# Rounded input of the matmuls stored in another order of its 16 chunks

## Chip, core and metric

One core of one Trainium2 chip. The metric is the device time of one execution in microseconds. Before: 3144.48 us, the median of 3 runs (3143.91 to 3145.55).

## What is computed

Two blocks one after the other on 256 tokens of width 2048; the first puts 16 learned tokens ahead (272 tokens). The first block has two layers: latent attention (16 heads), then a gated linear recurrence (RG-LRU with a causal convolution), each followed by a SwiGLU of width 5632. The second block has two layers of four kinds of attention side by side (dilated, stick-breaking, block-sparse, forgetting), with a gated output projection. Nearly all the arithmetic is products of this kind, with an RMS norm ahead:

```
h = h + mix(rms_norm(h, norm_mix[layer]))
h = h + swiglu(rms_norm(h, norm_ffn[layer]), ffn_w_gu[layer], ffn_w_down[layer])
def swiglu(h, w_gu, w_down):
    g, u = jnp.split(h @ w_gu, 2, axis=-1)
    return (jax.nn.silu(g) * u) @ w_down
```

Everything is float32.

## The kernel before

Features lie on the partitions: the hidden state h is [128, 16 chunks, 272 tokens], chunk k holding features 128 k to 128 k + 127. To keep float32 precision with matmuls on rounded numbers (fp32r), each operand is split into a rounded upper part and the rounded rest, and a product is three matmuls: w_hi x_hi, w_hi x_lo, w_lo x_hi. The input of every product with 2048 features is the tile x_hl, [128, 2, 16, 272] of 4-byte numbers: x_hi and x_lo are its two halves. A chunk is 272 x 4 = 1088 bytes of each partition, 4 x 256 + 64. h, 16 x 1088 = 17408 = 68 x 256 bytes, is allocated ahead of it.

Weights come by DMA on SP's queue in slots of 8 chunks of 256 columns (1 MB) into raw (four buffers). ScalarE rounds a slot into w_hi (L1123, L1130), VectorE makes w_lo = raw - w_hi (L1650, L1656), in two buffers each. A chunk of a slot is 1024 bytes of a partition.

TensorE uses a slot in use_slot (L634 to 665): for each of its 8 chunks k, for each of 2 output halves m of 128 rows, the three matmuls, so six per chunk and 48 per slot. turn (L674) does four slots: two column slots with chunks 0 to 7, then the same two with chunks 8 to 15; turns (L694) repeats this in a loop. The moving operand is a chunk of x, 272 columns in the first block's first layer and LRU input, 256 elsewhere. In the second half of an LRU turn (L918) it is columns 16 to 271 of the chunk, 64 bytes further. In FFN 1 (joint, L656 and L657) the two matmuls with w_hi are one of 512 columns over x_hi and x_lo together, followed by one of 256. In two slots of each unit of the second block (values=True) the roles are exchanged: 256 or 264 weight columns move and 128 columns of x are the stationary operand. The down projections of the FFNs read another tile, hid_hl, and the second block's output projection takes chunks 0 to 3 from head_hl, whose chunks are 1024 bytes. The latent projection (three_passes, L732) reads c_hi and c_lo, chunks of 1088 bytes, and goes on to another chunk after every three matmuls.

x_hl is written in these places. One chunk at a time: ScalarE L1204 (scaled_upper) and VectorE L1752 and L1786 (the rest, from h and the norm's gain). Two chunks at a time: split, ScalarE L1158 and VectorE L1704, from the recurrence's and the second block's results; split_ahead (L1154, L1698) does the same into head_hl. One chunk at a time from PSUM in the attention loop: ScalarE L1295 and VectorE L1875, with a chunk number that holds the loop's register r, through chunk_at:

```
def chunk_at(t, c):
    return t[:, c, :] if isinstance(c, int) else t[:, bass.ds(c, 1), :].rearrange("p o t -> p (o t)")
```

The order of work is written out by hand on each engine, with counting semaphores; DVE and ACT place the rounding of slots and the writing of results between each other in a fixed order.

Of the kernel before, what the change touches and what calls it, by code (L numbers as in the profile page):

```python
# [13 lines left out]
F32 = mybir.dt.float32  # L14
# [8 lines left out]
META = 16  # L23
# [106 lines left out]
def build(nc, xT, vecs, tables, wf, mla_w_in, mla_w_uq, mla_w_ukv, mla_w_o, lru_w_in, lru_y_gates,  # L130
# [3 lines left out]
    with ExitStack() as ctx:  # L134
# [237 lines left out]
        class Place:  # L372
            def __init__(self, n, p0, p1):
                self.n, self.p = n, (p0, p1)
# [17 lines left out]
        def up_place(f, half):  # L392
            return after(FFN[f], half * (FT + 4))
# [51 lines left out]
        def pieces(n, width, half):  # L445
# [16 lines left out]
            def joint(t, c):  # L462
# [2 lines left out]
            return [(heads[:, :, :, 0:NOPE], joint(hi, nope), joint(lo, nope)),  # L465
                    (heads[:, :, :, NOPE:QK], joint(hi, rope), joint(lo, rope))]

        def chunk_at(t, c):
            return t[:, c, :] if isinstance(c, int) else t[:, bass.ds(c, 1), :].rearrange("p o t -> p (o t)")

# [162 lines left out]
        def _(pe):  # L633
# [40 lines left out]
            def turn(place, rn, rp, kn, a_hi, a_lo, tokens, at_chunk=None, behind=None, values=False,  # L674
                     more=None, ahead=None, value_cols=256, joint=None, in_last=None):

                def target(b, moving):
                    if joint is not None:
                        return ps[:, b, :].rearrange("p (a t) -> p a t", a=2)
                    return bank(b, value_cols if moving else tokens)  # L680

                for i in range(4):
                    x, last = i % 2, i >= 2
                    if not last:
                        pair_wait(x, place.p[x] + rp)
                    moving = values and x == 0
                    use_slot(place.n + i, rn, kn, value_cols if moving else 256, kn * last, a_hi, a_lo,
                             [(target(2 * x + m, moving), slice(P * m, P * m + P)) for m in range(2)],
                             not last, last, moving, at_chunk if x == 0 else in_last if last else None,
                             (more or {}).get(i), ahead, joint)  # L690
                    if behind and i in behind:
                        behind[i]()

            def turns(place, count, kn, a_hi, a_lo, tokens, at_chunk=None, behind=None, add=0, joint=None):  # L694

                turn(place, add, add, kn, a_hi, a_lo, tokens, at_chunk, behind, joint=joint)
                with pe.Fori(1, count) as r:
                    turn(place, r + add, r + add, kn, a_hi, a_lo, tokens, joint=joint)
# [11 lines left out]
                    pe.wait_ge(x_ready, nm.hi0 + k + 1)  # L710
                return at_chunk

            xh, xl = x_hi[:, :, :], x_lo[:, :, :]
            swap = tb("swap")


# [166 lines left out]

            def ffn(f, nm, tokens):
                for half in range(2):
                    turns(up_place(f, half), FT, 8, x_hi[:, :, 0:tokens], x_lo[:, :, 0:tokens], tokens,
                          normed(nm) if half == 0 else None,
                          {1: lambda: sum_squares(nm, 8, tokens)} if half == 0 else None,
                          joint=x_hl[:, :, :, 0:SEQ] if tokens == SEQ else None)

                    def hidden(k):
                        pe.wait_ge(hid_ready, FT * (2 * f + half) + k // 2 + 1)
                    turns(down_place(f, half), 4, 11, hid_hi[:, :, 0:tokens], hid_lo[:, :, 0:tokens], tokens, hidden,
                          joint=hid_hl[:, :, :, 0:SEQ] if tokens == SEQ else None)
# [4 lines left out]
            def lru_turn(r, at_chunk=None):  # L899
                turn(LRU, LRT * r, LRT * r, 8, xh, xl, T, at_chunk,  # L900
                     {1: lambda: sum_squares(N_MIX1, 8, T)} if at_chunk else None)

                def gates(x):

                    n = LRU.n + 6 + x
                    if x or not isinstance(r, int):
                        pe.wait_ge(sig_made, 2 * x + 4 * r)
                    for c in range(2):
                        pe.wait_ge(xc_ready, 2 * x + c + 1 + 4 * r)
                        for g in range(2):  # L910
                            at = slice(W8 + P * (2 * c + g), W8 + P * (2 * c + g + 1))
                            hi, lo = w_hi[:, n % 2, at], w_lo[:, n % 2, at]
                            for i, (w, a) in enumerate(((hi, xc_hi), (hi, xc_lo), (lo, xc_hi))):
                                mm = pe.matmul(bank(4 + 2 * c + g), w, a[:, 2 * x + c, :], start=i == 0, stop=i == 2)  # L914
                                if x and c == g == i == 0:
                                    mm.then_inc(y_read, 1)
                    return mm
                turn(after(LRU, 1), LRT * r, LRT * r, 8, x_hi[:, :, META:T], x_lo[:, :, META:T], SEQ,  # L918
                     more={2: lambda: gates(0), 3: lambda: gates(1)})

            lru_turn(0, normed(N_MIX1))
# [3 lines left out]
            def split_pairs(count):  # L925
# [1 line left out]
                    if k % 2 == 0:  # L927
                        pe.wait_ge(sp_ready, count + k // 2 + 1)
                return at_chunk
            scan_hi, scan_lo = x_hi[:, :, 0:SEQ], x_lo[:, :, 0:SEQ]  # L930
            for half in range(2):
                for i in range(4):
                    if half == 0:
# [9 lines left out]
            ffn(1, N_FFN1, SEQ)  # L943


            xh2, xl2 = x_hi[:, :, 0:SEQ], x_lo[:, :, 0:SEQ]
            for layer in range(2):
                def scores2(u):
                    m, is_normed, _ = unit_kind(u)
# [165 lines left out]
        def _(act):  # L1115
# [39 lines left out]

            def split(src, blocks, tokens):
                for b in blocks:
                    act.activation(x_hi[:, 2 * b:2 * b + 2, 0:tokens], src[:, 2 * b:2 * b + 2, :], ACT.Copy).then_inc(sp_hi, 1)  # L1158

            def start(place, width, rn=0):  # L1160
                for i in range(2):
# [39 lines left out]
            def scaled_upper(nm, chunks, gain, tokens):  # L1201

                for c in chunks:
                    act.activation(x_hi[:, c, 0:tokens], h[:, c, T - tokens:T], ACT.Copy, scale=gain(c)).then_inc(xhi_made, 1)  # L1204

            def mix_gain(c):
                return vc("norm_mix", c)
# [84 lines left out]
            def pair_result(hs, r, banks=(0, 1)):  # L1292
                for x in range(2):
                    act.wait_ge(mo_made, 2 * hs + x + 1 + 4 * r)
                    act.activation(chunk_at(x_hi, 2 * hs + x + 4 * r), ps[:, banks[x], 0:T], ACT.Copy).then_inc(mo_hi, 1)  # L1295

            def values_out(hs, r):
                for x in range(2):
# [347 lines left out]
        def _(dve):  # L1646
# [54 lines left out]
            def split(src, blocks, tokens, count):  # L1701
                for b in blocks:
                    dve.wait_ge(sp_hi, count + b + 1)
                    dve.tensor_tensor(x_lo[:, 2 * b:2 * b + 2, 0:tokens], src[:, 2 * b:2 * b + 2, :],  # L1704
                                      x_hi[:, 2 * b:2 * b + 2, 0:tokens].bitcast(F32), ALU.subtract).then_inc(sp_ready, 1)

            def start(place, width, rn=0):
                for i in range(2):
# [36 lines left out]
            def into_norm(place, width, nm, gain, tokens, begin=0, joint=None):  # L1745

                ro = add_residual(place, tokens, nm, joint=joint)

                def scaled_lower(chunks):
                    for c in chunks:  # L1750
                        dve.wait_ge(xhi_made, nm.hi0 + c + 1)
                        dve.scalar_tensor_tensor(x_lo[:, c, 0:tokens], h[:, c, T - tokens:T], gain(c),  # L1752
                                                 x_hi[:, c, 0:tokens].bitcast(F32), ALU.mult, ALU.subtract).then_inc(x_ready, 1)
                for r in range(begin, 1):
                    turn(place, r, width, ro(r), width)
                with dve.Fori(max(begin, 1), 3) as r:
                    turn(place, r, width, ro(r), width)
                lo(place.n + 2, 3, width)
                lo(place.n + 3, 3, width)
                scaled_lower(range(8))  # L1760
                lo(place.n + 4, 3, W8)
                ro(3)(0)
                lo(place.n + 5, 3, W8)
                ro(3)(1)
                scaled_lower(range(8, 12))
                accumulate(nm, 7, tokens)
                fold(nm, tokens)
                scaled_lower(range(12, 16))
# [14 lines left out]
            def mix_lower(chunks):  # L1783
                for c in chunks:
                    dve.wait_ge(xhi_made, c + 1)
                    dve.scalar_tensor_tensor(x_lo[:, c, :], h[:, c, :], vc("norm_mix", c), x_hi[:, c, :].bitcast(F32),  # L1786
                                             ALU.mult, ALU.subtract).then_inc(x_ready, 1)

            quarter = W8 // 4
# [81 lines left out]
            def pair_result(hs, r, banks=(0, 1)):  # L1871
                for x in range(2):
                    k = 2 * hs + x + 4 * r
                    dve.wait_ge(mo_hi, k + 1)
                    dve.tensor_tensor(chunk_at(x_lo, k), ps[:, banks[x], 0:T], chunk_at(x_hi, k).bitcast(F32),  # L1875
                                      ALU.subtract).then_inc(mo_ready, 1)

            def pair_step(hs, r, widths=(4 * UQ, W8), behind_copy=None):
# [558 lines left out]
```

## Time and profile before

| | |
|---|---|
| median of 3 runs | 3144.48 us |
| the profiled execution's own time | 3144.48 us |
| its span, first to last instruction | 3142.7 us |
| TensorE busy | 3131.5 us |
| TensorE weight loads busy | 3011.1 us |
| VectorE busy | 1897.6 us |
| ScalarE busy | 1623.2 us |
| DMA | 551.02 MB, mean 175 GB/s |
| TensorE's share of the chain that ended last | 96% |

Busy time is the time in which at least one instruction of the engine ran; matmuls overlap each other, so their durations add up to more than it, and the pace of a stretch is read from the distance of starts in the timeline. There, "x2" are two matmuls of one kind one behind the other; a chunk begins with such a pair of w_hi matmuls, and after three matmuls comes the pair of its other output half.

### The profile page before, as it was taken

The numbers are of one execution on the slowest core, as the hardware profiler recorded it, in microseconds if no ns is written. First come the engines' busy times: TensorE is split into PE (matmuls) and PEld (weight loads), VectorE is DVE, ScalarE is ACT, GpSimd is POOL, SyncE is SP. The second block draws the span as 40 slices with busy tenths as digits, with TensorE's granted clock in tenths as the row PEclk, the third lists the DMA queues.
The fourth block names the chain that finished last, engine by engine and source line by source line (L and its number), as shares of the span: only waits on it lengthen the run. The fifth ranks groups of instructions, "written<-read, shape, count | busy, mean of one in ns | idle before, by whom it ended". The sixth has DMA issues, their size and how long they took to land.

```text
span 3142.7 us, 56446 instructions
## 1 busy us (share of the span) xinstructions
PE 3131.5 (100%) x23856; PEld 3011.1 (96%) x23856; DVE 1897.6 (60%) x2088; ACT 1623.2 (52%) x2129; POOL 0.2 (0%) x4
## 2 busy tenths in 40 slices
PE   9999999999999999999999999999999999999999
PEld 9999999999999999998888888889999999999999
DVE  7655555445554577766565565657667666666664
ACT  7654434333334366754443344447556655656663
POOL 0000000000000000000000000000000000000000
PEclk9999999999999999999999999999999999999999
DMA  7335555645556455555565555655556556655654
GB/s 238 120 118 178 175 177 175 193 158 174 174 174 203 155 179 173 177 188 186 189 213 185 165 185 191 212 169 169 174 167 176 167 165 184 176 168 168 174 157 146
DMA packets 530939, 551.02 MB, mean 175 GB/s; under 512 B 15472, under 2 KB 524528, under 8 KB 529648
## 3 DMA queue, kind: packets, MB, share of 16 engines
q1 hardware_dynamic: 530800, 549.00, 56.0%
q8 instruction: 107, 1.75, 0.2%
q14 instruction: 32, 0.26, 0.0%
HBM read 541.56 MB, written 2.10 MB: 173 GB/s over the span
## 4 chain that ended last, share of the span: by engine, by line
PE 96%; ACT 1%; DVE 1%; DMA 0%; issue 0%; SPq 0%; ACTq 0%; DVEq 0%
PE ps L661 64%; PE ps L656 16%; PE ps L657 8%; PE ps L736 2%; PE ps L1095 1%; PE ps L1007 1%; PE ps L804 1%; PE ps L998 1%; PE ps L1015 0%; PE ps L974 0%; PE ps L914 0%; PE ps L809 0%; PE ps L835 0%; ACT w_hi L1123 0%; DMA raw<-mla_w_in_dram 0%
## 5 line engine op out<-in xcount | busy, mean ns | idle before, releaser
L661 PE MATMUL ps<-x_hl,w_hi 128*128 128x256 f32 (+1 forms) x8864 | 1615.5, 284 | 4.1 <-DVE x_hl L1786 1.4
L661 PEld LDWEIGHTS ps<-x_hl,w_hi 128*128 128x128 f32 x8864 | 1370.0, 188 | 12.1 <-issue 4.5
L661 PE MATMUL ps<-x_hl,w_lo 128*128 128x256 f32 (+1 forms) x4432 | 1255.2, 283 | 0.0
L1656 DVE TENSOR_TENSOR w_lo<-raw,w_hi 128x1024 fp32r<-128x1024 f32 (+3 forms) x496 | 650.8, 1313 | 541.8 <-ACT w_hi L1130 541.6
L1130 ACT ACTIVATE w_hi<-raw 128x1024 fp32r<-128x1024 f32 (+3 forms) x496 | 559.4, 1129 | 674.4 <-PE ps L661 478.0
L1650 DVE TENSOR_TENSOR w_lo<-raw,w_hi 128x1024 fp32r<-128x1024 f32 (+2 forms) x496 | 595.1, 1201 | 471.5 <-ACT w_hi L1123 468.2
L661 PEld LDWEIGHTS ps<-x_hl,w_lo 128*128 128x128 f32 x4432 | 833.3, 188 | 0.0
L1123 ACT ACTIVATE w_hi<-raw 128x1024 fp32r<-128x1024 f32 (+2 forms) x496 | 513.1, 1036 | 371.0 <-PE ps L661 276.6
L656 PE MATMUL ps<-x_hl,w_hi 128*128 128x512 f32 x1408 | 493.2, 393 | 0.0
L657 PE MATMUL ps<-x_hl,w_lo 128*128 128x256 f32 x1408 | 396.1, 281 | 0.0
L656 PEld LDWEIGHTS ps<-x_hl,w_hi 128*128 128x128 f32 x1408 | 264.4, 188 | 60.5
L657 PEld LDWEIGHTS ps<-x_hl,w_lo 128*128 128x128 f32 x1408 | 264.9, 188 | 0.0
L661 PE MATMUL ps<-hid_hl,w_hi 128*128 128x272 f32 x1408 | 264.5, 288 | 0.0
L656 PE MATMUL ps<-hid_hl,w_hi 128*128 128x512 f32 x704 | 246.6, 395 | 0.0
L661 PEld LDWEIGHTS ps<-hid_hl,w_hi 128*128 128x128 f32 x1408 | 221.3, 189 | 0.0
L661 PE MATMUL ps<-hid_hl,w_lo 128*128 128x272 f32 x704 | 203.2, 289 | 0.0
L657 PE MATMUL ps<-hid_hl,w_lo 128*128 128x256 f32 x704 | 197.3, 280 | 0.0
L661 PE MATMUL ps<-w_hi,x_hl 128*128 128x256 f32 (+1 forms) x1024 | 184.4, 282 | 0.1
L656 PEld LDWEIGHTS ps<-hid_hl,w_hi 128*128 128x128 f32 x704 | 132.4, 188 | 31.3
L661 PEld LDWEIGHTS ps<-w_hi,x_hl 128*128 128x128 f32 x1024 | 157.1, 188 | 0.2 <-issue 0.2
L661 PE MATMUL ps<-w_lo,x_hl 128*128 128x256 f32 (+1 forms) x512 | 143.8, 281 | 0.0
L657 PEld LDWEIGHTS ps<-hid_hl,w_lo 128*128 128x128 f32 x704 | 132.6, 188 | 0.0
(304 smaller groups left out, 2565.6 us busy)
## 6 DMA issues: line engine op xcount, KB each, us to landing
raw<-ffn_w_gu_dram SPq DMA_DIRECT2D x176, 1024.0 KB, 5.0
raw<-w_in_dram SPq DMA_DIRECT2D x128, 1024.0 KB, 5.5
raw<-ffn_w_down_dram SPq DMA_DIRECT2D x64, 1408.0 KB, 6.6
raw<-w_out_dram SPq DMA_DIRECT2D x32, 1024.0 KB, 5.5
raw<-lru_w_in_dram SPq DMA_DIRECT2D x24, 1024.0 KB, 5.4
raw<-mla_w_o_dram SPq DMA_DIRECT2D x16, 1024.0 KB, 5.7
raw<-lru_w_o_dram SPq DMA_DIRECT2D x16, 1024.0 KB, 5.8
raw<-lru_y_gates_dram SPq DMA_DIRECT2D x8, 1280.0 KB, 5.8
```

The costliest lines, as they stand in the source:

```text
L656: pe.matmul(out, hi[:, k, c], joint[:, :, k0 + k, :], start=first and k == 0, stop=False)
L657: mm = pe.matmul(out[:, 0, :], lo[:, k, c], x_of[0], start=False, stop=last and k == kn - 1)
L661: mm = pe.matmul(out, l, r, start=first and k == 0 and i == 0, stop=last and k == kn - 1 and i == 2)
L736: mm = pe.matmul(out, wt[:, k, at:at + P], x[:, k, :], start=first and k == rows[0] and i == 0, stop=last and k == rows[-1] and i == 2)
L804: return pe.matmul(out(x, i), qn[:, x, q0:q0 + P], kn[:, x, 0:keys], start=start, stop=not start)
L998: mm = pe.transpose(ps[:, 4 + hd, a:a + P], s2[:, hd, a:a + P], tb("ident"))
L1007: pe.matmul(out, v2[:, 0, vh], p2[:, hd, 0:256], start=True, stop=False)
L1095: mm = pe.matmul(bank(2 * x + m, SEQ), w[:, k - 8, P * m:P * m + P], a[:, k, :], start=False, stop=k == KD - 1 and i == 2)
L1123: e = act.activation(h_part, r, ACT.Copy)
L1130: e = act.activation(h_part, r, ACT.Copy)
L1650: e = dve.tensor_tensor(l_part, r, h_part.bitcast(F32), ALU.subtract)
L1656: e = dve.tensor_tensor(l_part, r, h_part.bitcast(F32), ALU.subtract)
```

## The change

Chunk c of x_hi and of x_lo is stored at place 4 (c mod 4) + c div 4 of its 16 places instead of place c. Chunks 0, 1, 2, 3 lie at places 0, 4, 8, 12, chunks 4 to 7 at 1, 5, 9, 13, and so on. Every reader and writer is changed alike: Spread wraps the tile for TensorE's reads, and a pair of chunks 2 b, 2 b + 1 is written with a step of four places. The order in which chunks are written and used stays, as do all waits. In the attention loop chunk 2 hs + x + 4 r is at place_of(2 hs + x) + r. hid_hl, head_hl, c_hi and the weights keep their places.

The diff without its unchanged lines:

```diff
@@ -465,6 +465,22 @@
+        def place_of(c):
+
+            return 4 * (c % 4) + c // 4
+
+        def two_of(b):
+
+            return slice(place_of(2 * b), place_of(2 * b) + 5, 4)
+
+        class Spread:
+
+            def __init__(self, tile):
+                self.tile = tile
+
+            def __getitem__(self, ix):
+                return self.tile[ix[:-2] + (place_of(ix[-2]), ix[-1])]
+
@@ -710,7 +726,7 @@
-            xh, xl = x_hi[:, :, :], x_lo[:, :, :]
+            xh, xl = Spread(x_hi), Spread(x_lo)
@@ -883,10 +899,10 @@
-                    turns(up_place(f, half), FT, 8, x_hi[:, :, 0:tokens], x_lo[:, :, 0:tokens], tokens,
+                    turns(up_place(f, half), FT, 8, Spread(x_hi[:, :, 0:tokens]), Spread(x_lo[:, :, 0:tokens]), tokens,
-                          joint=x_hl[:, :, :, 0:SEQ] if tokens == SEQ else None)
+                          joint=Spread(x_hl[:, :, :, 0:SEQ]) if tokens == SEQ else None)
@@ -915,7 +931,7 @@
-                turn(after(LRU, 1), LRT * r, LRT * r, 8, x_hi[:, :, META:T], x_lo[:, :, META:T], SEQ,
+                turn(after(LRU, 1), LRT * r, LRT * r, 8, Spread(x_hi[:, :, META:T]), Spread(x_lo[:, :, META:T]), SEQ,
@@ -927,7 +943,7 @@
-            scan_hi, scan_lo = x_hi[:, :, 0:SEQ], x_lo[:, :, 0:SEQ]
+            scan_hi, scan_lo = Spread(x_hi[:, :, 0:SEQ]), Spread(x_lo[:, :, 0:SEQ])
@@ -943,7 +959,7 @@
-            xh2, xl2 = x_hi[:, :, 0:SEQ], x_lo[:, :, 0:SEQ]
+            xh2, xl2 = Spread(x_hi[:, :, 0:SEQ]), Spread(x_lo[:, :, 0:SEQ])
@@ -1155,7 +1171,7 @@
-                    act.activation(x_hi[:, 2 * b:2 * b + 2, 0:tokens], src[:, 2 * b:2 * b + 2, :], ACT.Copy).then_inc(sp_hi, 1)
+                    act.activation(x_hi[:, two_of(b), 0:tokens], src[:, 2 * b:2 * b + 2, :], ACT.Copy).then_inc(sp_hi, 1)
@@ -1201,7 +1217,7 @@
-                    act.activation(x_hi[:, c, 0:tokens], h[:, c, T - tokens:T], ACT.Copy, scale=gain(c)).then_inc(xhi_made, 1)
+                    act.activation(x_hi[:, place_of(c), 0:tokens], h[:, c, T - tokens:T], ACT.Copy, scale=gain(c)).then_inc(xhi_made, 1)
@@ -1292,7 +1308,7 @@
-                    act.activation(chunk_at(x_hi, 2 * hs + x + 4 * r), ps[:, banks[x], 0:T], ACT.Copy).then_inc(mo_hi, 1)
+                    act.activation(chunk_at(x_hi, place_of(2 * hs + x) + r), ps[:, banks[x], 0:T], ACT.Copy).then_inc(mo_hi, 1)
@@ -1701,8 +1717,8 @@
-                    dve.tensor_tensor(x_lo[:, 2 * b:2 * b + 2, 0:tokens], src[:, 2 * b:2 * b + 2, :],
-                                      x_hi[:, 2 * b:2 * b + 2, 0:tokens].bitcast(F32), ALU.subtract).then_inc(sp_ready, 1)
+                    dve.tensor_tensor(x_lo[:, two_of(b), 0:tokens], src[:, 2 * b:2 * b + 2, :],
+                                      x_hi[:, two_of(b), 0:tokens].bitcast(F32), ALU.subtract).then_inc(sp_ready, 1)
@@ -1749,8 +1765,8 @@
-                        dve.scalar_tensor_tensor(x_lo[:, c, 0:tokens], h[:, c, T - tokens:T], gain(c),
-                                                 x_hi[:, c, 0:tokens].bitcast(F32), ALU.mult, ALU.subtract).then_inc(x_ready, 1)
+                        dve.scalar_tensor_tensor(x_lo[:, place_of(c), 0:tokens], h[:, c, T - tokens:T], gain(c),
+                                                 x_hi[:, place_of(c), 0:tokens].bitcast(F32), ALU.mult, ALU.subtract).then_inc(x_ready, 1)
@@ -1783,7 +1799,7 @@
-                    dve.scalar_tensor_tensor(x_lo[:, c, :], h[:, c, :], vc("norm_mix", c), x_hi[:, c, :].bitcast(F32),
+                    dve.scalar_tensor_tensor(x_lo[:, place_of(c), :], h[:, c, :], vc("norm_mix", c), x_hi[:, place_of(c), :].bitcast(F32),
@@ -1872,7 +1888,8 @@
-                    dve.tensor_tensor(chunk_at(x_lo, k), ps[:, banks[x], 0:T], chunk_at(x_hi, k).bitcast(F32),
+                    at = place_of(2 * hs + x) + r
+                    dve.tensor_tensor(chunk_at(x_lo, at), ps[:, banks[x], 0:T], chunk_at(x_hi, at).bitcast(F32),
```

## Rows read from the trace of the kernel before

**Rows 1.** The page, parts 1 and 2: busy time of each engine, granted clock
```profile
PE 3131.5 (100%) x23856; PEld 3011.1 (96%) x23856; DVE 1897.6 (60%) x2088; ACT 1623.2 (52%) x2129; POOL 0.2 (0%) x4
...
PEclk9999999999999999999999999999999999999999
```

**Rows 2.** Groups by shape, TensorE: names, shapes, xcount | busy us, mean ns
```profile
L661 PE MATMUL ps<-x_hl,w_hi 128*128 128x256 f32 x4736 | 839.2, 280 | 0.9 <-DVE x_hl L1704 0.7
L661 PE MATMUL ps<-x_hl,w_hi 128*128 128x272 f32 x4128 | 776.5, 288 | 3.3 <-DVE x_hl L1786 1.4 <-DVE w_lo L1650 0.9 <-DVE w_lo L1792 0.7
L661 PE MATMUL ps<-x_hl,w_lo 128*128 128x256 f32 x2368 | 660.4, 279 | 0.0
L661 PE MATMUL ps<-x_hl,w_lo 128*128 128x272 f32 x2064 | 594.8, 288 | 0.0
L656 PE MATMUL ps<-x_hl,w_hi 128*128 128x512 f32 x1408 | 493.2, 393 | 0.0
L657 PE MATMUL ps<-x_hl,w_lo 128*128 128x256 f32 x1408 | 396.1, 281 | 0.0
```

**Rows 3.** Timeline, TensorE, 2288.7 to 2297.3 us (second block): start us, us, what
```profile
2288.76 0.39 PE L661 MATMUL ps<-x_hl,w_hi 128*128 128x256 f32 x2
...
2289.47 0.40 PE L661 MATMUL ps<-x_hl,w_hi 128*128 128x256 f32 x2
...
2290.17 0.40 PE L661 MATMUL ps<-x_hl,w_hi 128*128 128x256 f32 x2
...
2290.88 0.40 PE L661 MATMUL ps<-x_hl,w_hi 128*128 128x256 f32 x2
...
2291.57 0.39 PE L661 MATMUL ps<-x_hl,w_hi 128*128 128x256 f32 x2
...
2294.37 0.39 PE L661 MATMUL ps<-x_hl,w_hi 128*128 128x256 f32 x2
```

**Rows 4.** Timeline, TensorE, 1178.5 to 1180.8 us (an LRU turn's second half)
```profile
1179.32 0.40 PE L661 MATMUL ps<-x_hl,w_hi 128*128 128x256 f32 x2
...
1180.02 0.40 PE L661 MATMUL ps<-x_hl,w_hi 128*128 128x256 f32 x2
...
1180.71 0.28 PE L661 MATMUL ps<-x_hl,w_hi 128*128 128x256 f32 x1
```

**Rows 5.** Chain that ended last, in order of time: start us, us, what
```profile
227.27 93.82 PE ps L661 x750
```

**Rows 6.** Timeline, TensorE, first and last matmul of 1408 (FFN 1, second up loop)
```profile
1762.58 0.39 PE L656 MATMUL ps<-x_hl,w_hi 128*128 128x512 f32 x1
...
2008.87 0.28 PE L657 MATMUL ps<-x_hl,w_lo 128*128 128x256 f32 x1
```

**Rows 7.** Timeline, TensorE, first and last of 83 matmuls (latent projection)
```profile
83.67 0.29 PE L736 MATMUL ps<-c_lo,w_hi 128*128 128x272 f32 x1
...
93.94 0.29 PE L736 MATMUL ps<-c_hi,w_lo 128*128 128x272 f32 x1
```

**Rows 8.** Timeline, TensorE, weights as moving operand: first of 48, and the next slot
```profile
2323.67 0.39 PE L661 MATMUL ps<-w_hi,x_hl 128*128 128x256 f32 x2
...
2329.32 0.41 PE L661 MATMUL ps<-x_hl,w_hi 128*128 128x256 f32 x2
```

**Rows 9.** Timeline, TensorE, head_hl as moving operand: first of 24, and what follows
```profile
2591.97 0.40 PE L661 MATMUL ps<-head_hl,w_hi 128*128 128x256 f32 x2
...
2594.81 0.40 PE L661 MATMUL ps<-x_hl,w_hi 128*128 128x256 f32 x2
```

**Rows 10.** Lines 1154, 1158, 1295: engine op xcount: ns min/median/max, first and last start
```profile
L1154 ACT ACTIVATE head_hl<-yT x4: 614/616/619, 2528.6 to 3031.3; 128x512 fp32r<-128x512 f32 x4
...
L1158 ACT ACTIVATE x_hl<-yT x12: 614/617/632, 2540.8 to 3067.3; 128x512 fp32r<-128x512 f32 x12
...
L1295 ACTq FUSED_REGOPS  x12: 46/48/57, 100.6 to 191.3; - x12
```

**Rows 11.** Waits of TensorE: engine line <- whom: us in total, times, longest
```profile
PE ps L661 <- DVE x_hl L1704: 0.7, 2, 0.5
```

## Prediction

> **What bounds the kernel now.** Read the page first: TensorE is busy for 3131.5 of 3142.7 us with 23856 matmuls, VectorE for 60% and ScalarE for 52% [rows 1]. The granted clock has a 9 in all 40 slices, the highest digit: 2.4 GHz from end to end [rows 1]. Nothing but the pace of the matmuls can move this kernel by more than its few idle microseconds.
>
> So the next question is which matmuls the change touches. The groups by shape give those whose moving operand is x_hl: 4736 + 2368 = 7104 with 256 columns, 4128 + 2064 = 6192 with 272, and 1408 + 1408 = 2816 in pairs of 512 and 256 [rows 2], together 16112. (The mean durations in these rows, 280 to 393 ns, overlap; the pace is the distance between starts.) Another 16 units x 2 slots x 48 = 1536 matmuls have x as the stationary operand.
>
> The third view is the timeline, read for distances. Inside a loop with 256 columns the chunks of six matmuls start 0.71, 0.70, 0.71 and 0.69 us apart, and the four chunks after them take 2.80 us beside 2.81 [rows 3]. So 48 matmuls take 5.61 us, a pace of 116.9 ns where 256 columns at 2.4 GHz are 106.7 ns, and it is not even: the chunk from 2290.88, chunk 7, has 115 ns a matmul, the others 117 to 118. That chunk starts 7 x 1088 bytes into the tile, 192 bytes past a multiple of 256. In the second half of an LRU turn the same chunks are read from column 16 on, 64 bytes further; there chunk 6 has the 0.69 and chunk 5 0.70 [rows 4], and 6 x 1088 + 64 is again 192 bytes past a multiple of 256. So **the start address modulo 256 bytes shows in the pace**, by 2 to 3 ns of 117. Call it the offset: before, it is 0, 64, 128, 192 for four successive chunks, then again 0.
>
> **The change part by part.**
>
> Places. Four places are 4352 bytes = 17 x 256, so after the change the offset of chunk c is 64 (c div 4): four chunks in a row have one offset, then comes the next. In one turn (slots with chunks 0 to 7 twice, then 8 to 15 twice) the offset changes 8 times in 32 chunks instead of 32 times. All 16 places are still used equally often, so every offset has its quarter of the matmuls. If a matmul's time depends on its own offset alone, the sum over the 16112 matmuls is the same: term 0. That shifts of 4352 bytes do nothing is seen in [rows 3]: 2.81 and 2.80 us for four chunks and the four that lie 4352 bytes from them.
>
> What is not excluded is that the time depends on the matmul before, too, or on how its address moves against that of the weights (1024 bytes a chunk, always offset 0). Three rows bound this. (a) The paces as they are: 116.9 ns at 256 columns [rows 3]; 93.82 us / 750 = 125.1 ns at 272 [rows 5]; (2008.87 - 1762.58) / 1407 = 175.0 ns in the pairs [rows 6]. (b) The offset changes twice as often: in the latent projection the chunk changes every 3 matmuls; 82 distances in 93.94 - 83.67 us are 125.2 ns [rows 7]. (c) The offset never changes: with the weights as moving operand it is always 0, and 48 matmuls take 5.65 us, 117.7 ns [rows 8]; with head_hl, 1024 bytes a chunk, 24 take 2.84 us, 118.3 ns (read to 0.01 us, so good to 0.4) [rows 9]. From (b), fewer changes gain: 0.1 ns for one change less in six matmuls, so about -0.1 ns x 16112 = -1.6 us, since the change removes three quarters of them. From (c), a fixed offset costs 0.8 to 1.4 ns at 256 columns; but it is offset 0, whose chunks are at 117 to 118 ns already. I take 0 between them, for each side has one row.
>
> The trace disagrees with the simplest rule for this pace. By the Trainium skill, page "TensorE: Matmul & The Clock Gate", section "Back-to-back issue gap", warm matmuls follow each other every N / 2.4 + 2.5 ns, 109 ns here, with no term for where the operand lies. By it the sum is again 0 and neither rival below can happen; the rows show 115 to 118 ns, and an offset that counts.
>
> x as stationary operand (1536 matmuls): the weight load's address moves in the same way; its pace of 117.7 ns [rows 8] belongs to a cycling offset. Term 0, by the same argument; one nanosecond each way would be 1.5 us.
>
> ScalarE and VectorE writes. The pair split wrote two chunks with a gap of 16 columns and now has a gap of four places. A pair without any gap took 616 ns (head_hl), one with the small gap 617 ns (x_hl) [rows 10]: a step between blocks costs nothing. If the larger one cost something, TensorE waited for this split 0.7 us in all, twice [rows 11]; if each of the two writes behind those waits took twice its time, on both engines, that would be 4 x 0.62 = 2.5 us, the far end. Below, nothing can be gained beyond 0.7 us. The single-chunk writes change their address alone. In the attention loop the address in a register is r instead of 4 r; the 12 register instructions of 48 ns on ScalarE [rows 10] stay, and lie beside matmuls: term 0, at most 0.6 us. No wait, semaphore, DMA or order of use is touched, on SP's queue or elsewhere; nothing becomes late.
>
> **Sum.** The profiled execution took 3144.48 us by its own time, 1.8 us of it outside the span of 3142.7; that is also the median. 3144.48 + 0 = 3144.5 us.
>
> About 0.2%, 6.3 us, is what a measurement of this kernel can tell from no change; spread over 16112 matmuls that is 0.39 ns each.
>
> **Rivals.**
>
> Slower: a standing offset is a slow mode. The quick chunk at offset 192 is quick because the addresses were moving against the weights, and gets no quicker share when four such chunks follow each other; everything then goes at the pace of the two rows with a fixed offset. For it: both fixed rows [rows 8, 9] are above 116.9. Against: both have offset 0, and the chunks at offset 0 are slow in the cycling order too. Price: 7104 x 0.8 = 5.7 us, with head_hl's pace 7104 x 1.4 = 9.9; at 272 columns and in the pairs no fixed row exists; by their smaller spread 0.1 ns x 9008 = 0.9 us. In all 6.6 to 10.8: 3151.1 to 3155.3 us. It decides from a mean loss of 0.39 ns on, which is half of the row's 0.8.
>
> A little faster: every change of offset costs, as (b) has it: -1.6 us, 3142.9 us. That is within what can be told. **Faster by over 0.2%** needs four times that: the loss at a change would have to be 4 ns, or the chunks at offset 192 would have to sink by another 1.6 ns to 113 with the others where they are, because the quick state needs a few matmuls to build up. The timeline does not exclude it; nothing shows it. Price 3136 to 3138 us.
>
> No effect since the placement is no different to the hardware: this is refuted by the offset seen in [rows 3, 4], but gives the same number as the forecast.
>
> **How the numbers follow.** Forecast (own offset alone, with the small gain or loss of up to 0.39 ns): 0.60. Slower rival beyond 6.3 us: 0.25, the larger because two rows point there. Faster beyond 6.3 us: 0.15. The range reaches to 3154 us, most of the slower rival with its bounds, and down to 3138 us, the near end of the faster one. The likeliest is 3144.5 us.
>
> **What would show it.** Right: in the timeline four chunks in a row at 0.70 to 0.71 us, four at 0.69 us or so, their mean again 116.9 ns; 125.1 and 175.0 ns on average in the other two stretches; writes at 617 ns; the clock at 9 throughout. The slower rival: 0.71 us for chunks at every offset. The faster one: a distance of 0.68 us in chunks 12 to 15. Wrong altogether would be a change in hid_hl matmuls, which keep their places, or an idle TensorE.

## The result and the profile after

The changed kernel takes 3155.73 us (median of 7 runs, 3155.06 to 3156.21), the kernel before 3145.06 us beside it on the same chip (7 runs): a ratio of 1.0035, with the interval 1.0026 to 1.0044. That is 10.7 us slower, where no change was forecast, and 1.7 us beyond the upper end of the range.

The page of the changed kernel, busy time of each engine and granted clock, answers to [rows 1]:

```profile
PE 3143.3 (100%) x23856; PEld 3021.2 (96%) x23856; DVE 1899.0 (60%) x2088; ACT 1623.6 (51%) x2129; POOL 0.2 (0%) x4
...
PEclk9999999999999999999999999999999999999999
```

TensorE has grown by 11.8 us of busy time (3131.5 before), the span by 11.7 (3142.7 to 3154.4). The clock is at 2.4 GHz in every slice, TensorE is as full as before, and the other engines moved by 1.4 us at most, beside it. So the same matmuls came at a slower pace.

What the prediction costed at nothing next to them: the split over two chunks and the register instruction, then TensorE's wait for the split, against [rows 10, 11]:

```profile
L1174 ACT ACTIVATE x_hl<-yT x12: 614/617/633, 2550.0 to 3079.0; 128x512 fp32r<-128x512 f32 x12
...
L1311 ACTq FUSED_REGOPS  x12: 55/56/65, 101.2 to 191.9; - x12
```

```profile
PE ps L677 <- DVE x_hl L1720: 0.5, 2, 0.3
```

The split takes 617 ns with a gap of four places as with a gap of 16 columns, TensorE waits 0.5 us for it where it waited 0.7, and the register instruction went from 48 to 56 ns, 12 times, beside matmuls.

Where the 11.7 us came from is read by adding up, over the whole trace, the distances from each matmul's start to the next one's, by moving operand and shape. A program did this from the records; its totals:

| moving operand, columns | before, us | after, us | difference |
|---|---|---|---|
| x_hl, 256 | 862.3 | 867.4 | +5.2 |
| x_hl, 272 | 778.5 | 782.1 | +3.6 |
| x_hl, pairs 512 + 256 | 493.2 | 495.2 | +2.1 |
| weights as moving operand, x_hl stationary in nearly all | 193.4 | 194.1 | +0.7 |
| hid_hl, all its shapes | 510.9 | 510.8 | 0.0 |

The first four make the 11.6 of 11.7 us. All of it lies on matmuls that touch x_hl, whose places changed, and none on hid_hl, whose places did not.

Three stretches show it in single rows. First the timeline of the loop of [rows 3] in the changed kernel. Its 32 chunks of six matmuls are used in four slots of eight: chunks 0 to 7, again 0 to 7, then 8 to 15 twice. The rows are the starts of the second slot's first chunk, then of every fourth one after it (each a change of offset), and of the last two of the 32:

```profile
2299.41 0.41 PE L677 MATMUL ps<-x_hl,w_hi 128*128 128x256 f32 x2
...
2302.29 0.40 PE L677 MATMUL ps<-x_hl,w_hi 128*128 128x256 f32 x2
...
2305.12 0.40 PE L677 MATMUL ps<-x_hl,w_hi 128*128 128x256 f32 x2
...
2307.97 0.40 PE L677 MATMUL ps<-x_hl,w_hi 128*128 128x256 f32 x2
...
2310.80 0.40 PE L677 MATMUL ps<-x_hl,w_hi 128*128 128x256 f32 x2
...
2313.65 0.40 PE L677 MATMUL ps<-x_hl,w_hi 128*128 128x256 f32 x2
...
2315.03 0.39 PE L677 MATMUL ps<-x_hl,w_hi 128*128 128x256 f32 x2
...
2315.71 0.39 PE L677 MATMUL ps<-x_hl,w_hi 128*128 128x256 f32 x2
```

From there on, 24 matmuls at each offset take 2.88 us at offset 0 (120.0 ns each), 2.83 at 64 (117.9), 2.85 at 128 (118.8) and 2.83 at 192 (117.9); before it was 2.80 and 2.81 us for every four chunks. In the last slot offset 128 takes 2.85 again, but offset 192 has 0.68 us a chunk, 113 ns (2315.03 to 2315.71). So the same offset, in the same loop, went at two paces.

Second, the 750 matmuls with 272 columns in the chain that ended last (93.82 us in [rows 5]), and third the 1408 in pairs of [rows 6]:

```profile
227.99 94.20 PE ps L677 x750
```

```profile
1768.67 0.39 PE L672 MATMUL ps<-x_hl,w_hi 128*128 128x512 f32 x1
...
2016.05 0.28 PE L673 MATMUL ps<-x_hl,w_lo 128*128 128x256 f32 x1
```

They are at 94.20 / 750 = 125.6 ns (125.1 before) and 247.38 / 1407 = 175.8 ns (175.0 before). Nothing is late: the distances of over 400 ns, in which TensorE waits, add up to 10.4 us before and 10.5 us after. The 17840 matmuls of the first four lines cost 11.6 us / 17840 = 0.65 ns more each.

### The profile page after: what moved, and what is told of

Read it like the earlier page. It is cut to its first block, busy times and chain, and to the rows that moved or that the text cites. A ratio compares the mean times of both kernels' runs of the same rounds, so it can differ in the third digit from the quotient of the medians.

```text
span 3154.4 us, 56455 instructions
## 1 busy us (share of the span) xinstructions
PE 3143.3 (100%) x23856; PEld 3021.2 (96%) x23856; DVE 1899.0 (60%) x2088; ACT 1623.6 (51%) x2129; POOL 0.2 (0%) x4
## 4 chain that ended last, share of the span: by engine, by line
PE 96%; ACT 1%; DVE 1%; DMA 0%; issue 0%; SPq 0%; ACTq 0%; DVEq 0%
PE ps L677 65%; PE ps L672 16%; PE ps L673 8%; PE ps L752 2%; PE ps L1111 1%; PE ps L1023 1%; PE ps L820 1%; PE ps L1014 0%; PE ps L1031 0%; PE ps L990 0%; PE ps L930 0%; PE ps L825 0%; PE ps L851 0%; ACT w_hi L1139 0%; DMA raw<-mla_w_in_dram 0%
## 5 line engine op out<-in xcount | busy, mean ns | idle before, releaser
L677 PEld LDWEIGHTS ps<-x_hl,w_hi 128*128 128x128 f32 x8864 | 1376.5, 189 | 11.7 <-issue 5.5
```

What stands on the lines that cost most here:

```text
L677: mm = pe.matmul(out, l, r, start=first and k == 0 and i == 0, stop=last and k == kn - 1 and i == 2)
```

## The experiments

**Theories.** A: each relation of the two addresses, that of x_hl and that of the weights, has its own pace when it stands; an order that moves through them goes at another pace, and the quickest standing one may beat both kernels. B: the cost lies in the jumps of 4352 bytes between successive chunks, whatever the offset. C: each matmul's pace hangs on its own offset alone (what the forecast took), so that a standing offset has the pace that it has in the kernel before.

In the tables below, 256, 272 and pairs are totals as in the table above, "loop" is the pace of 96 matmuls in the loop of [rows 3], between two rows of its timeline, which are shown for most kernels; a total stands for nearly 7300, 6192 and 2816 matmuls. A time is that of a single execution where no number of runs is given; seven executions of the kernel before, side by side, lie within 2 us. All twelve kernels do the whole computation.

### Four standing offsets

x_hl gets 1280 bytes a chunk in place of 1088, so that each chunk has the same offset, 0, 64, 128 or 192 bytes in turn. To make room, some small tiles are laid over others whose contents are dead at that time. This is the edit for 192 (the others have 0, 16 and 32 for 48):

```
-        x_hl = sb("x_hl", [P, 2, KD, T], F32R)
+        x_hl = sb("x_hl", [P, 2, KD, 320], F32R)[:, :, :, 48:48 + T]
-            ms = sb("ms", [P, 2, MS], F32, s)
+            ms = raw[:, 0:2, 8 * 256:8 * 256 + MS]
-            sil = sb("sil", [P, 2, T], F32, s)
-            gated = sb("gated", [P, 2, T], F32, s)
+            sil = xn[:, 0:2, :]
+            gated = xn[:, 2:4, :]
-            lt = sb("lt", [P, 4, T], F32, s)
+            lt = xn[:]
-            s2 = sb("s2", [P, 4, 384], F32, s)
+            s2 = raw[:, :, SLOT - 384:SLOT]
```

Expected, of offset 0, 64, 128 and 192:

> The kernel before with 1280 bytes from chunk to chunk of x_hl, so that every chunk starts at a multiple of 256 bytes (offset 0); some small tiles are moved to make room. Theory A (a standing offset sets the pace, as read from the changed kernel's stretches at that offset): 256 columns at 119 to 120 ns a matmul, 272 at 125.8 to 126.3, a pair 347 to 355 ns; 3165 to 3178 us. Rival B (the steps of 4352 bytes between chunks cost, whatever the offset): the steps are small here, so 3144 to 3147 us. Rival C (each matmul's time depends on its own offset alone): offset 0 as in the cycling order, 117.8 and 125.5 ns, 3149 to 3153 us.

> As e1, every chunk 64 bytes past a multiple of 256. Theory A: 256 columns at 117.7 ns, 272 at 126.5 to 127.0, a pair about 353 ns; 3160 to 3168 us. Rival B: 3144 to 3147 us. Rival C: 117.7 and 125.2 ns, 3149 to 3153 us.

> As e1, every chunk 128 bytes past a multiple of 256. Theory A: 256 columns at 118.8 ns, 272 at 126.5, a pair about 351 to 352 ns; 3160 to 3170 us. Rival B: 3144 to 3147 us. Rival C: 117.0 and 125.9 ns, 3147 to 3151 us.

> As e1, every chunk 192 bytes past a multiple of 256. Theory A: 256 columns at 117.7 ns in slots of one weight buffer and 113.0 in those of the other, 272 at 123.2, a pair about 353 ns; 3122 to 3132 us, faster than both kernels. Rival B: 3144 to 3147 us. Rival C: 115.3 and 123.6 ns, 3127 to 3133 us.

| | time, us | loop, ns | 256, us | 272, us | pairs, us |
|---|---|---|---|---|---|
| before (0, 64, 128, 192 in turn) | 3145.1 | 116.9 | 862.3 | 778.5 | 493.2 |
| after (four chunks each) | 3155.7 | 118.6 | 867.4 | 782.1 | 495.2 |
| offset 0 | 3168.5 | 120.0 | 878.4 | 783.4 | 493.3 |
| offset 64 | 3155.8 | 117.8 | 864.7 | 789.5 | 494.8 |
| offset 128 | 3164.2 | 118.6 | 870.0 | 788.3 | 494.6 |
| offset 192 | 3124.7 | 113.3 | 851.0 | 768.8 | 497.8 |
| mean of the four | 3153.3 | 117.4 | 866.0 | 782.5 | 495.1 |

Timeline of offset 0, the ninth chunk of that loop (the first of its second slot) and the one 96 matmuls on, and its 750 matmuls in the chain that ended last:

```profile
2300.50 0.40 PE L661 MATMUL ps<-x_hl,w_hi 128*128 128x256 f32 x2
...
2312.02 0.40 PE L661 MATMUL ps<-x_hl,w_hi 128*128 128x256 f32 x2
```

```profile
227.69 94.05 PE ps L661 x750
```

The same two views of offset 192, which was timed in four runs (ratio to the kernel before 0.9934, 0.9918 to 0.9951), then its page:

```profile
2286.50 0.39 PE L661 MATMUL ps<-x_hl,w_hi 128*128 128x256 f32 x2
...
2297.38 0.39 PE L661 MATMUL ps<-x_hl,w_hi 128*128 128x256 f32 x2
```

```profile
226.65 92.56 PE ps L661 x750
```

```profile
PE 3111.3 (100%) x23856; PEld 2985.5 (96%) x23856; DVE 1897.8 (61%) x2088; ACT 1623.6 (52%) x2129; POOL 0.2 (0%) x4
```

The loop takes 10.88 us for 96 matmuls where offset 0 takes 11.52, the 750 matmuls 92.56 where it takes 94.05; TensorE's busy time is 3111.3 us. The low byte of one address is worth 44 us, 1.4% of the kernel. And **the mean of the four standing kernels is the changed kernel**, to 1.4 us or less at each shape and 2.4 us in the time, while the kernel before is 8 us quicker than this mean though it uses the same four offsets equally. That is against C, by which offset 0 would have 117.8 ns in the loop and not 120.0: a matmul's own offset does not settle its pace. hid_hl is at 510.9 us in all four, so the moved small tiles cost nothing there.

A's working missed at two places. Offset 64 is 4 us below its range. And offset 192 was to have 117.7 ns with one weight buffer and 113.0 with the other: the loop above has 113.3 ns with both. The slower pace is there all the same, but for whole stretches. The same loop four units further on, 200 us later, two rows 96 matmuls apart:

```profile
2487.12 0.40 PE L661 MATMUL ps<-x_hl,w_hi 128*128 128x256 f32 x2
...
2498.43 0.40 PE L661 MATMUL ps<-x_hl,w_hi 128*128 128x256 f32 x2
```

These are 11.31 us, 117.8 ns. Of the 974 chunks of six matmuls with 256 columns at relation 192 that no wait interrupts, 620 are below 115 ns a matmul and 330 between 117.3 and 118.3. So a standing offset has no single pace, and the column "loop" is one stretch; the totals are what compares the kernels.

### Whose address counts

Offset 0 for x_hl as in the first kernel above, but the weights 64 bytes further (16 columns before them, 48 behind, to keep the rest in place), and one more small tile of the first attention, mean_eps, laid over another (every kernel from here on in which x_hl has gaps has this too); and the kernel before with the same shift and nothing else:

```
+        before_w = sb("before_w", [P, 16])
...
+        behind_w = sb("behind_w", [P, 48])
```

> e1 (every chunk of x_hl at offset 0) with w_hi and w_lo moved by 64 bytes, so that every stationary operand of the large loops lies 64 bytes past a multiple of 256. Theory R (it is the offset of the moving operand less that of the weights that sets the pace): 0 - 64 is 192, as in e4: 256 columns at 113.5 ns, 272 at 123.3, about 3125 us. Theory P (the moving operand's place alone): as e1, 120.0 and 126.7 ns, 3168 us. Both places on their own: a third pace.

> The kernel before with w_hi and w_lo moved by 64 bytes and nothing else. Theory R (relation alone): the relations still go through all four values upward, only begun at another one, 3143 to 3147 us with the 0.69 us chunk one further on (k mod 4 = 0 in place of 3). If the weights' own place counts: more than 3 us away from 3144.8.

The first takes 3123.18 us, like offset 192 (3124.65) and unlike offset 0 (3168.52), from which only the weights' place and that of mean_eps differ. Its totals are 848.7, 768.4 and 497.8 us, those of offset 192 to 2.3 us. Timeline, the same two chunks:

```profile
2286.38 0.39 PE L663 MATMUL ps<-x_hl,w_hi 128*128 128x256 f32 x2
...
2297.26 0.39 PE L663 MATMUL ps<-x_hl,w_hi 128*128 128x256 f32 x2
```

The second takes 3144.03 us against 3144.72, with 861.6, 778.5 and 493.1 us. Its timeline, five successive chunks of the loop of [rows 3], from the ninth on:

```profile
2291.58 0.40 PE L663 MATMUL ps<-x_hl,w_hi 128*128 128x256 f32 x2
...
2292.27 0.39 PE L663 MATMUL ps<-x_hl,w_hi 128*128 128x256 f32 x2
...
2292.98 0.40 PE L663 MATMUL ps<-x_hl,w_hi 128*128 128x256 f32 x2
...
2293.69 0.40 PE L663 MATMUL ps<-x_hl,w_hi 128*128 128x256 f32 x2
...
2294.39 0.40 PE L663 MATMUL ps<-x_hl,w_hi 128*128 128x256 f32 x2
```

The first chunk, number 0 modulo 4, now has the 0.69 us, and the others 0.71, 0.71 and 0.70; in [rows 3] the quick one was number 3. hid_hl kept its place here while the weights moved, and its total stays at 510.8 us in both kernels. So **what counts is x_hl's address less the weights', modulo 256 bytes** (192 is 0 - 64), and when all four relations take turns, it does not matter where the turn begins. The Trainium skill says on the page "TensorE: Matmul & The Clock Gate", section "Step-by-step: what each phase is for", that loading the next tile's weights takes no read bandwidth from the running matmul. The kernels with x_hl at offset 0, 45 us apart by the place of the weights, do not agree with a load and a matmul that leave each other untouched; the measurement decides. Which of the two slows the other no row shows.

### Jumps, or the order of the relations

The changed kernel's placement with gaps: the chunks with equal c mod 4 lie together, 1280 bytes apart, and the four groups 5184 bytes. Successive chunks are then still one group apart, but their offset is 64 (c mod 4), as before. Then two other orders in x_hl without gaps: one that goes down through the relations at each chunk, and one that goes to and fro between two relations, with offsets 0, 64, 0, 64 for four chunks and 128, 192, 128, 192 for the next four ("two by two"):

```
-        x_hl = sb("x_hl", [P, 2, KD, T], F32R)
+        x_all = sb("x_hl", [P, 2, 4, 1296], F32R)
...
-            return 4 * (c % 4) + c // 4
+            a, b = 320 * (c // 4) + cols.start, 320 * (c // 4) + cols.stop
+            return x_all[:, part, c % 4, a:b]
```

```
-            return 4 * (c % 4) + c // 4
+            return 4 * (c // 4) + 3 - c % 4
```

```
-            return 4 * (c % 4) + c // 4
+            return c % 2 + 8 * (c % 4 // 2) + 2 * (c // 4)
```

> The changed kernel's places (four chunks in a row 5184 bytes apart, the next four 1280 bytes further), but with gaps such that the offset is 64 (c mod 4) again, as before the change. Theory A (how long an offset stands decides): the gain of cycling is back, 117.0, 125.0 and 175.0 ns as before the change, 3143 to 3147 us. Rival B (far steps between chunks cost): as after the change, 3154 to 3158 us.

> Places 3, 2, 1, 0, 7, 6, 5, 4 and so on: the offset changes at every chunk by -64 instead of +64. If any change at every chunk is enough: 3143 to 3148 us. If the upward cycle is special: away from that, up to the mean of the four standing offsets, 3153 us, or beyond.

> Places c mod 2 + 8 ((c mod 4) div 2) + 2 (c div 4): offsets 0, 64, 0, 64 for four chunks, then 128, 192, 128, 192. The offset changes at every chunk, but between two values. If a change at every chunk is enough: 3143 to 3148 us. If the cycle through all four matters: 3150 to 3156 us.

Far jumps with the old cycle took 3144.42 us, median of 10 runs, ratio 0.9999 (0.9989 to 1.0008): the time of the kernel before, though its chunks lie as far apart as the changed kernel's (5184 bytes for 4352). Its timeline, the two chunks of the loop and the first and last of the 1408 in pairs:

```profile
2292.37 0.39 PE L682 MATMUL ps<-x_hl,w_hi 128*128 128x256 f32 x2
...
2303.60 0.39 PE L682 MATMUL ps<-x_hl,w_hi 128*128 128x256 f32 x2
```

```profile
1763.42 0.39 PE L677 MATMUL ps<-x_hl,w_hi 128*128 128x512 f32 x1
...
2009.71 0.28 PE L678 MATMUL ps<-x_hl,w_lo 128*128 128x256 f32 x1
```

11.23 us are 117.0 ns, and 246.29 us / 1407 are 175.0 ns. That ends B: a jump of 5184 bytes costs nothing, and the whole 11 us hang on the order of the offsets.

Descending took 3156.55 us (871.3, 784.7 and 492.0 us: +9.0, +6.2, -1.2 against before), two by two 3154.20 us (865.9, 782.5, 494.8). Five successive chunks of the descending kernel:

```profile
2298.64 0.40 PE L677 MATMUL ps<-x_hl,w_hi 128*128 128x256 f32 x2
...
2299.34 0.40 PE L677 MATMUL ps<-x_hl,w_hi 128*128 128x256 f32 x2
...
2300.05 0.40 PE L677 MATMUL ps<-x_hl,w_hi 128*128 128x256 f32 x2
...
2300.76 0.41 PE L677 MATMUL ps<-x_hl,w_hi 128*128 128x256 f32 x2
...
2301.49 0.40 PE L677 MATMUL ps<-x_hl,w_hi 128*128 128x256 f32 x2
```

Here no chunk has less than 0.70 us, and one has 0.73. Both orders change the offset at every chunk, as the kernel before does, and both are slower than it. A change at every chunk is thus not what makes it quick; going up by 64 bytes at each chunk does it, going down does not, and going to and fro between two neighbours costs nearly what standing for four chunks does (3154.20 us, a single run, against 3155.73).

### Relations between the four

x_hl at 160 bytes (40 for 48 in the first edit), and x_hl at 0 with the weights 32 bytes further, which is 224:

> As e4, every chunk of x_hl 160 bytes past a multiple of 256, the weights at one. The relation of the two addresses is 160. If the pace goes over evenly between the relations tried: between e3 (128) and e4 (192), 256 columns at 116 ns, about 3144 us. If it has steps at 64 bytes: equal to e3, 3164 us, or to e4, 3125 us.

> x_hl at multiples of 256, the weights 32 bytes past one: relation 224, between e4 (192) and e1 (0). Evenly: 256 columns at 117 ns, about 3147 us. In steps of 64: equal to e4, 3125 us, or to e1, 3168 us. If the best relation lies beyond 192: below 3123 us.

| relation | time, us | loop, ns | 256, us | 272, us | pairs, us |
|---|---|---|---|---|---|
| 160 | 3139.3 | 118.6 | 868.8 | 768.3 | 488.4 |
| 192 | 3124.7 | 113.3 | 851.0 | 768.8 | 497.8 |
| 224 | 3158.4 | 118.3 | 869.0 | 784.2 | 497.8 |

The loop at 160, then its 1408 matmuls in pairs; and the loop at 224:

```profile
2279.64 0.40 PE L661 MATMUL ps<-x_hl,w_hi 128*128 128x256 f32 x2
...
2291.03 0.40 PE L661 MATMUL ps<-x_hl,w_hi 128*128 128x256 f32 x2
```

```profile
1752.45 0.39 PE L656 MATMUL ps<-x_hl,w_hi 128*128 128x512 f32 x1
...
1996.39 0.28 PE L657 MATMUL ps<-x_hl,w_lo 128*128 128x256 f32 x1
```

```profile
2302.82 0.40 PE L663 MATMUL ps<-x_hl,w_hi 128*128 128x256 f32 x2
...
2314.18 0.40 PE L663 MATMUL ps<-x_hl,w_hi 128*128 128x256 f32 x2
```

Neither an even course between the relations tried (3144 and 3147 us) nor steps of 64 bytes gives these times. 192 is a narrow best place for 256 columns: 32 bytes to either side cost 5 ns a matmul in this loop, and 18 us or 2.4 ns a matmul in the totals, since at 192 a part of the stretches stays near 118 ns. For 272 columns 160 is as good, and for the pairs 160 is better than 192 by 9.4 us: 243.94 us / 1407 = 173.4 ns. No single place is best for all three.

### Each stage at its own relation

The pairs belong to FFN 1 alone, whose x_hl is written afresh. So relation 192, but FFN 1's chunks written and read 32 bytes lower:

```
+        x_pad = sb("x_hl", [P, 2, KD, 320], F32R)
+        x_hl = x_pad[:, :, :, 48:48 + T]
+        x_ffn1 = x_pad[:, :, :, 40:40 + T]
...
+                xf = x_ffn1 if nm is N_FFN1 else x_hl
-                    act.activation(x_hi[:, c, 0:tokens], h[:, c, T - tokens:T], ACT.Copy, scale=gain(c)).then_inc(xhi_made, 1)
+                    act.activation(xf[:, 0, c, 0:tokens], h[:, c, T - tokens:T], ACT.Copy, scale=gain(c)).then_inc(xhi_made, 1)
```

> e4 (relation 192), but in FFN 1, where a pair of 512 and 256 columns is used, the chunks are written and read 32 bytes lower, at relation 160. The costs add by stage if each stage's pace depends on its own relation alone: e4's 3124.65 less its 4.6 us and e9's 4.7 us in the pairs, 3114 to 3117 us. If something passes from stage to stage, or the finer offset matters for the writes: nearer to 3125 us.

It took 3115.00 us, median of 4 runs, ratio 0.9904 (0.9887 to 0.9920). Its 1408 matmuls in pairs, first and last:

```profile
1753.22 0.39 PE L658 MATMUL ps<-x_hl,w_hi 128*128 128x512 f32 x1
...
1997.16 0.28 PE L659 MATMUL ps<-x_hl,w_lo 128*128 128x256 f32 x1
```

243.94 us, as at 160, with 851.0 us at 256 and 768.8 at 272 columns, as at 192: the two gains add. This version beats the kernel before by 29.7 us and the changed one by 40.7.

## Why the prediction was wrong

**The step that failed** is in the part on the places: "If a matmul's time depends on its own offset alone, the sum over the 16112 matmuls is the same: term 0", and the choice between the bounds, "I take 0 between them". The dependence on the weights' address and on what came before was named there, as not excluded, and costed at nothing. The runs put in its place: four standing relations with a mean of 866.0, 782.5 and 495.1 us for the three shapes, which is what the change brings (867.4, 782.1, 495.2), and a rising turn through them that costs 862.3, 778.5 and 493.2. Leaving the rising turn is the loss; the far jump is not.

**The bound from (b) had the wrong sign.** Faster change in the latent projection (125.2 against 125.1 ns) was read as "fewer changes gain", -1.6 us. The changed kernel has a quarter of the changes and is slower, and two by two and descending have as many as before and are slower too: the number of changes does not set the time. Those two stretches differ in operand as well, and 0.1 ns between them said nothing of the change's direction. The working also slipped: with three quarters of the changes removed, 0.1 ns for one less in six matmuls is -1.2 us, not -1.6, and a gain of 6.3 us over the changes removed (three quarters of 13296 / 6 + 2816 / 4, so 2190) is 3 ns at each, not 4. Neither moves the forecast.

**One of the two rows for a standing offset was none.** In [rows 8] the weights move and always start at offset 0, but x_hl, the stationary operand, takes the four offsets in turn. By what the shifted weights showed, the relation turns there. The price of 0.8 ns came from this row.

**The slower rival is what happened**, its chance 0.25 where 0.60 went to no change. Its price came near at the top by errors that cancel. For 256 columns it had 5.7 to 9.9 us, and 5.2 was measured. For 272 columns and the pairs it had 0.9 us "by their smaller spread", and these brought 3.6 + 2.1 = 5.7 us. The stationary x_hl, put at 0, brought 0.7. The evenness of [rows 5, 6] was an average over four relations; a small spread between such averages does not bound what one relation does. The 1.7 us by which the range was missed lie in this term.

**Its mechanism was right in one half.** A loop does fall to the standing paces (offset 0 at 120.0, 64 at 117.9, 128 at 118.8 ns, within 0.2 ns of the standing kernels' 120.0, 117.8, 118.6). But that offset 192 "gets no quicker share" holds for one slot of two: 117.9 in the third quarter of the stretch above, 113 in the last, which is the standing 113.3. Nor is a standing offset a slow mode as such: standing at 192 is the quickest of all. The sinking to 113 that the faster rival asked for thus did happen in places; the "others where they are" did not.

**The point of decision** held: 0.39 ns a matmul was to decide, 0.65 was measured, and the time left the bound of 0.2%. The formula of the Trainium skill, page "TensorE: Matmul & The Clock Gate", section "Back-to-back issue gap", gives 109 ns at 256 columns whatever the address, and one and the same loop here runs at 113.3 to 120.0 ns by address. But the section calls it the gap of an isolated matmul and says that in a stream with a weight load for each matmul both set the spacing; the prediction left this out. That fits the runs better, for here the weights' address counts.

**Right were** the terms at nothing: the split's 617 ns, the registers, the waits, the clock, hid_hl; also that the start address modulo 256 bytes shows in the pace, which led to the experiments, and that steps of 4352 bytes do nothing in themselves.

**Not settled.** Why a rising turn is quicker than its parts, and why one relation has two paces: offset 192 above in successive slots and, when it stands, in whole stretches, and offset 0 in FFN 1, where the total of 493.3 us is the mean of a first up loop at 173.5 ns and a second at 176.7. What came before the stretch may choose, but no run took that apart; the weight buffer alone does not. Which accesses meet in the memory is not shown by any row. The shifts of the weights by 64 and 32 bytes moved them against hid_hl too, whose total hardly changed (510.8 and 510.3 us for 510.9); but its chunks of 1088 bytes take turns, and a standing place for it was not tried. Nor was an own place for the LRU turns that read x_hl from column 16 on: under relation 192 they stand at relation 0, and the first 144 matmuls of the kind, from 1117.23 us on, have 120.0 ns where the kernel before has 117.0 (from 1126.31).

## What to carry to other kernels

Where TensorE is full and nothing waits, work out the start address of the moving operand less that of the weights, modulo 256 bytes, for each loop; a tile's row length (here 1088 bytes) decides whether it stands or turns. Then time some fixed relations, by padding the row and shifting the start, and choose for each shape: here 192 bytes for 256 and 272 columns and 160 for the pairs, 30 us of 3145. Compare whole kernels or totals, since one stretch can show either of two paces. An operand's layout is never free because it is "the same work": price a change of it per matmul (0.4 ns x 16000 is 6 us), and where no row shows the new address pattern, give the other side more than a quarter.

## What the runs showed of the hardware

- The pace of back-to-back fp32r matmuls, each with its weight load, depends on the two operands' relative start address: 113.3 to 120.0 ns at 256 columns, 92.56 to 95.05 us for 750 at 272, 173.4 to 176.7 ns in pairs. In one and the same loop it repeats to 0.1 ns between kernels (10.88 us both with x_hl and with the weights moved).
- 32 bytes matter: 118.6, 113.3 and 118.3 ns in that loop, 868.8, 851.0 and 869.0 us in the totals, at 160, 192 and 224.
- The best relation depends on the number of columns (488.4 us at 160 against 497.8 at 192 in the pairs, 868.8 against 851.0 at 256 columns).
- One relation can have two paces: 113.3 and 117.8 ns at 192 in two loops of one kernel, 173.5 and 176.7 ns at 0 in the two up loops of FFN 1.
- The order of the relations counts: 3144.4 us rising by 64 bytes at each chunk, 3156.6 falling, 3154.2 to and fro.
- Distance does not matter: chunks 5184 bytes apart are as quick as neighbours (ratio 0.9999).
